# Sums of eight sampled states' products: accumulating copies on ScalarE in place of a free-axis sum on VectorE

## What was changed

The DVE instruction that sums the products of an early state is taken out, with its wait on the product. In its place ACT makes two copies in place of 128 x 256 elements, each with an accumulated sum, right behind its decay of that state, at the end of its unit's work.

```diff
@@ stage2_act @@
                 if n in EARLY_AT:
                     pair_act(act, EARLY_AT.index(n))
+                    pair_sum_act(act, EARLY_AT.index(n))
@@ pair_dve @@
             if i == 0:
                 dve.wait_ge(sig("sample_cols").sem, 2)
-            if i < EARLY_STATES and 0 in halves:
-                dve.wait_ge(sig("prod_done").sem, i + 1)
-                nc.vector.tensor_reduce(CQ[:, :, i:i + 1], PRP(i).rearrange(
-                    "p (v k) -> p v k", v=2), AX.X, ALU.add).then_inc(sig("cq_done").up(), 1)
             dve.wait_ge(sig("c_decayed").sem, i + 1)
```

## What the kernel has to compute

```python
def _mlstm_chunk_step(carry, inp):
    C, n, m = carry
    ...
    dec = jnp.exp(inter - m_row)
    num = jnp.einsum('bhts,bhsv->bhtv', sc, v) + dec[..., None] * jnp.einsum('bhvk,bhtk->bhtv', C, q)
    ...
    C_new = dc[..., None, None] * C + jnp.einsum('bhs,bhsv,bhsk->bhvk', ws, v, k)
```

## The kernel as it stood

| what | value |
|---|---|
| time, median of 3 runs (lowest, highest) | 1721.22 us (1720.06, 1721.45) |
| the profiled execution's own time | 1716.74 us |
| its span in the trace | 1714.8 us |
| PE / DVE / ACT / POOL busy over the span | 99% / 56% / 34% / 30% |
| granted PE clock, mean | 0.999 of full speed |
| PE busy in 342 to 354 us | 12.00 of 12 us |
| PE busy in 354 to 402 us, four stretches of 12 us | 11.44, 10.10, 11.00, 9.71 us |
| DVE busy in the same four | 10.74, 9.50, 9.82, 8.60 us |
| ACT busy in the same four | 6.91, 6.61, 6.64, 5.02 us |
| the eight DVE sums | start at 351.6 to 398.9 us |

### Profiler output for the unedited kernel

The page is one execution under the profiler, slowest core; times in us unless marked ns, Lnnn a source line. Parts: engine busy times, 40 slices in busy tenths (PEclk is TensorE's granted clock), DMA queues, the critical chain, the costliest instruction groups (busy, mean ns, idle before and its releaser), DMA issues.

```text
span 1714.8 us, 22688 instructions
## 1 busy us (share of the span) xinstructions
PE 1694.7 (99%) x8122; PEld 1295.7 (76%) x8122; DVE 966.3 (56%) x1924; ACT 588.2 (34%) x1441; POOL 520.1 (30%) x551
## 2 busy tenths in 40 slices
PE   9999999999999999999999999999999999999998
PEld 5577765878888888744458888888888888889643
DVE  1455554786666656474662653366436644566775
ACT  1421234554565234352321123331243134533312
POOL 0152200633322002152003552246414643122640
PEclk9999999999999999999999999999999999999999
DMA  8413654856755234451121342236233673845333
GB/s 278 141 63 92 133 109 80 258 172 156 225 176 171 92 93 140 160 186 49 60 100 50 65 126 75 75 98 170 85 98 106 177 211 120 292 148 165 123 111 112
DMA packets 306543, 229.02 MB, mean 134 GB/s; under 512 B 165120, under 2 KB 263456, under 8 KB 306039
## 3 DMA queue, kind: packets, MB, share of 16 engines
q1 hardware_dynamic: 220024, 197.66, 37.8%
q10 hardware_dynamic: 86406, 29.91, 6.8%
HBM read 178.46 MB, written 55.94 MB: 137 GB/s over the span
## 4 chain that ended last, share of the span: by engine, by line
PE 91%; DVE 3%; issue 3%; POOL 2%; ACT 1%; ACTq 0%; DVEq 0%; POOLq 0%
PE PS L3863 51%; PE PS L2680 13%; PE PS L625 4%; PE PS L2216 3%; PE PS L309 3%; PE PS L414 3%; PE PS L2254 2%; PE PS L2227 2%; PE PS L2251 2%; PE PS L1024 1%; PE PS L1017 1%; PE PS L637 1%; DVE WK L788 1%; POOL RING L1303 0%; PE PS L2781 0%
## 5 line engine op out<-in xcount | busy, mean ns | idle before, releaser
L3863 PE MATMUL PS<-HT,RING 128*128 128x258 f32 (+2 forms) x1776 | 443.7, 382 | 1.3 <-issue 1.2
L3863 PEld LDWEIGHTS PS<-HT,RING 128*128 128x128 f32 x1776 | 329.3, 190 | 49.9 <-issue 5.7
L3941 ACT ACTIVATE BIG<-PS 128x256 f32<-128x256 f32 (+2 forms) x140 | 53.7, 383 | 410.0 <-PE PS L3863 405.6
L3863 PE MATMUL PS<-BIG,RING 128*128 128x258 f32 (+1 forms) x656 | 159.1, 381 | 0.0
L3863 PEld LDWEIGHTS PS<-BIG,RING 128*128 128x128 f32 x656 | 123.3, 190 | 18.1 <-issue 0.2
L3863 PE MATMUL PS<-BIG,WK 128*128 128x258 f32 (+1 forms) x448 | 113.5, 384 | 0.9 <-DVE BIG L3327 0.9
L3863 PE MATMUL PS<-HT,CST 128*128 128x256 f32 (+2 forms) x432 | 109.9, 382 | 0.1
L2680 PE MATMUL PS<-BIG 128*128 128x512 f32 x232 | 106.6, 597 | 0.5 <-DVE BIG L4046 0.5
L3863 PEld LDWEIGHTS PS<-BIG,WK 128*128 128x128 f32 x448 | 82.6, 190 | 15.8 <-issue 4.3
L3863 PEld LDWEIGHTS PS<-HT,CST 128*128 128x128 f32 x432 | 79.8, 190 | 11.6 <-DVE BIG L4040 0.9
L625 PE MATMUL PS<-WK,RING 128*128 128x344 f32 x288 | 84.1, 452 | 0.0
(11 more groups left out here) (497 smaller groups left out, 3208.1 us busy)
## 6 DMA issues: line engine op xcount, KB each, us to landing
RING<-in_w_in_a SPq DMA_DIRECT2D x14, 1024.0 KB, 6.4
WK<-in_cache_mem_kv SPq DMA_DIRECT2D x56, 256.0 KB, 5.7
RING<-in_w_kv_b SPq DMA_DIRECT2D x12, 1024.0 KB, 5.3
RING<-in_w_in_b SPq DMA_DIRECT2D x12, 1024.0 KB, 5.5
WK<-in_cache_win SPq DMA_DIRECT2D x40, 256.0 KB, 5.1
window_key_value_rows<-WK ACTq DMA_DIRECT2D x148, 64.0 KB, 2.2
RING<-in_w_mkv SPq DMA_DIRECT2D x16, 512.0 KB, 4.9
BIG<-in_x_prompt SPq DMA_DIRECT2D x16, 512.0 KB, 3.2
```

The costliest lines, as they stand in the source:

```text
L3863: last = nc.tensor.matmul(PS[:, bank, 0:mid - lo], weight_block(u // 2, s, k), h_block(layer_of(u), u % 2, t, k), start=(k == 0 and j not ...
L3941: nc.scalar.activation(part(u, n2 if j == 0 else n1, lo, mid), PS[:, banks(u)[0], 0:mid - lo], ACT.Copy).then_inc(sig("projections_copied" ...
```

## Forecast, written ahead of the run

The prediction took the state buffers' loop as the bound, not PE: about three turns cost 1.5 to 2.4 us and the last late state 1.18, about 3 us in all, giving 1724.2 us, range 1719.5 to 1728.0.

## Measured

Run time stayed within half a per cent, up by 0.20%.

The changed kernel takes 1723.46 us (median of 20 runs, 1719.58 to 1726.90), the kernel before, run beside it, 1720.42 us (median of 20 runs, 1717.44 to 1724.22). The ratio is 1.0020 with a 95% interval of 1.0013 to 1.0027: slower by about 3.0 us, clear of the noise, and just at the 0.2% that the prediction's chances are told by.

A forecast was written before the change was run, and what follows sets the result against it.

The forecast's parts named there:

- What bounds the stage: Eight-state stretch: the state buffers' loop holds PE up, not PE's load; every second state's products start 13.54 us apart, against about 11.8.
- Where the sums fall: On ACT between decay and next unit's exponential: a late product now costs PE 1.18 us more.
- Where products are on time: At the start of the early states: the change's cost comes out near zero.
- How long the sums are: On ACT, per state: two copies of 0.40 us with reads of 0.19 us, about 1.18 us; 9.4 us in all.
- What VectorE gives back: In the unit after a decay: DVE gives back up to 0.68 us, as its sum stood ahead of the first half.
- What a turn grows by: In the state buffers' loop: each turn grows by 0.5 to 0.8 us.
- How many times it is paid: In the early states: about three turns give 1.5 to 2.4 us, and the last late state adds 1.18 us outright.
- The sum: Over the early states: loop turns of 1.5 to 2.4 us plus 1.18 us make a loss of about 3 us.
- The other side: In the stretch: DVE is the true limit, 0.68 us leaves every turn, about 1717.5 us; faster by over 0.2% had chance 0.11.
- The clock: PE behind 402 us: busy throughout, so the loss stays to the end; no clock cost was given.

## Review

### Why the prediction was right, and which of its terms were not

The main cause of the measured loss of 3.0 us is the place of ScalarE's sums: they stand between a state's decay, which often waits for a late product, and the exponential that the next unit's scores wait for. With the sums one unit later and all else as in the change, the kernel took 1720.48 us against 1720.43 before. With the state loads issued earlier, so that products come on time, and the sums where the change puts them, it took 1715.84 us against 1717.13 for the old sum with the same loads. With the sums made twice in the same place it lost 6.3 us. How much of the 3.0 us is the delay itself and how much is the clock of TensorE (PE), which fell behind its stalls, stays open.

- **What bounds the stage.** The prediction named the loop of the three state buffers (load, product, decay, outer product in two halves, store, next load) and not an engine's load of work. Right: issuing the loads earlier alone took the kernel before from 1720.43 to 1717.13 us and ScalarE's waits for products from 7.1 to 0.7 us.
- **Where the sums fall.** It said that they lengthen the way from a late product to PE. Right: from the last late product's end to PE's next transposes it was 2.54 us before and 3.33 after.
- **Where products are on time.** It said that the sums cost next to nothing there. Right for this size: in the first three states the second half of the outer product started 6.60 to 7.08 us behind the decay before and 6.71 to 7.25 after.
- **How long the sums are.** It took 1.18 us for the four instructions of a state, the sum of their durations. That term was too large: they overlap, and from the first's start to the next instruction's it is 0.80 us.
- **What VectorE gives back.** It gave VectorE up to 0.68 us in each unit that follows a decay, as its sum stood ahead of the first half of the outer product, and so let a turn of the loop grow by only 0.5 to 0.8 us. This step failed. With the eight sums taken out and nothing in their place the kernel took 1719.97 us against 1720.43, not told from no gain, and with ScalarE's sums added and VectorE's kept it lost 3.9 us against the change's 3.0, with the same ratio of 1.0020. The loop goes through the second half, which stands a unit later behind work that waits for PE. It started 5.92 us behind a late decay with VectorE's sum and 5.96 without, while the first half came 0.59 us earlier. With ScalarE's sums it started 6.72 us behind at full clock, whether VectorE's were kept or not.
- **What a turn grows by.** 0.80 us with nothing given back is the upper end of the predicted 0.5 to 0.8. The size was met by two errors that cancel, 1.18 in place of 0.80 and 0.4 to 0.7 in place of nothing.
- **How many times it is paid.** It counted three turns of the loop and the last state. In the changed kernel's one trace three decays waited for a product, the last among them, which gives 3 x 0.80 = 2.4 us. Whether that is the usual number was not observed, as each execution has its own late states.
- **The sum.** About 4 x 1.18 = 4.7 us of loss less 1.1 to 2.0 us given back came to 3. The runs say 2.4 to 3.2 us (three or four times 0.80), next to nothing given back, and a part for the clock that the prediction did not have. That the loss came out at the predicted 3.0 us is luck in part. The median of 1723.46 us lies 0.7 us under the predicted 1724.2 because the forecast counted from 1721.22 us, the median of three runs, and the kernel before took 1720.42 in twenty.
- **The other side.** The route to a faster kernel was that VectorE is the true limit. It falls with the run without any sum.
- **The clock.** The prediction had PE's idle time cost only itself. In the changed kernel's trace PE stood still twice for over 3 us and then ran at a lower granted clock. Behind the first of these stalls the second half started 8.40 us behind the decay, 1.68 us more than where the clock read 1.00. The mean granted clock of the runs was 0.9984 against 0.9993, and 0.0009 of 1720 us is 1.5 us, about half of the loss. This is an estimate from clocks that are given to three places, and no run held the clock alone: the kernel with doubled sums lost 6.3 us with a clock of 0.9990.

### What to carry to other kernels

When work moves to an engine with idle time, look at which instruction comes right behind the new place and who waits for it. Idle time in front of a wait on a late buffer can't be used by work that is put behind that wait; the same sums one unit later were free. Take the cost of short instructions from start to start, not from durations, and before crediting an engine with the time taken off it, see whether it would only wait for someone else.

### What the runs showed of the hardware

PE's granted clock fell to its lower level behind two stalls. Stretches of the kernel after (us, then busy us of PE, its weight loads, DVE, ACT and POOL with instructions in brackets, granted clock, DMA share, GB/s):

```profile
370.00:372.00 2.00, 0.85 (x4) 0.39 (x3) 0.00 (x0) 0.00 (x0) 1.40 (x2) 1.00 0.68 146
372.00:374.00 2.00, 0.00 (x0) 0.00 (x0) 0.05 (x1) 1.96 (x7) 0.01 (x1) 1.00 1.04 363
374.00:376.00 2.00, 1.33 (x7) 1.20 (x8) 1.93 (x8) 1.31 (x5) 0.00 (x0) 0.86 1.01 366
376.00:378.00 2.00, 2.00 (x6) 1.53 (x6) 0.40 (x2) 0.75 (x2) 1.88 (x3) 0.50 0.03 11
378.00:380.00 2.00, 2.00 (x11) 1.74 (x10) 0.83 (x4) 0.88 (x2) 0.75 (x1) 0.78 0.00 0
```

PE did nothing from about 370.85 to 374.26 us. When it went on, the clock fell, to 0.50 in 376 to 378 us, which is 1.2 of 2.4 GHz: PE is fully busy there with 6 matmuls, where 12 us of full work at 1.00 hold 67, about 11 in 2 us. Behind the stall at 402 us it was 0.54 and 0.60. The Trainium skill (TensorE: Matmul & The Clock Gate, What's actually happening) says that a gate halves the clock when PE has been idle and releases it under load; the trace agrees, with both levels. In the trace before, whose longest wait of PE in the stage was 2.1 us, every stretch from 318 to 600 us read 1.00. A wait can thus cost PE more than its length.

The length of one wait does not settle it. With ScalarE's sums added and VectorE's kept, the clock fell to 0.50 in 376 to 378 us behind waits of 1.53 and 0.41 us, and again in 406 to 408 us behind one of 2.52. With the sums made twice, PE waited fifteen times in the stage, 9.0 us in all and up to 2.2 at once, and the clock read 1.00 in every stretch of 12 us. This fits its higher mean clock (0.9990 against 0.9984) at twice the loss.

Also unexpected was how much single executions differ. The same kernel before took 1716.50 to 1725.50 us in 35 runs, a spread three times the effect, and part of that goes with the clock: the four executions at 0.998 took 1723.5 to 1725.5 us, the fourteen at 1.000 took 1716.5 to 1722.2. The load that feeds the fourth state landed 4.6 us after its second part was issued in one profiled execution (362.64 to 367.2 us, kernel before) and 6.4 us in the other (364.16 to 370.6 us, changed kernel). So the 9.6 us between these two traces are, by an estimate from their rows, 2.4 us of sums, 3.4 us of clock (twice 1.68), 1.8 us of this one load, 1.3 us from ahead of the stage, and 0.7 us unexplained.
